# First tile's projections from raw input: fp32 products on gain-scaled weights, rstd applied to their outputs

**Profile.** How to read it: one execution, slowest core, us unless ns; L and a number is a source line. 1 busy time by engine, 2 the same in 40 slices (tenths; PEclk the granted TensorE clock), 3 DMA queues, 4 the chain that set the end, 5 groups by cost and what they waited for, 6 DMA issues and landing times.

```text
span 595.9 us, 10872 instructions
## 1 busy us (share of the span) xinstructions
PE 540.7 (91%) x4060; PEld 494.8 (83%) x4060; DVE 425.6 (71%) x837; ACT 305.3 (51%) x732; POOL 304.1 (51%) x281
## 2 busy tenths in 40 slices
PE   0899999999896799889999998899999999899992
PEld 0899999999856799888999997687778778579992
DVE  4889998999998967897578021756876877873144
ACT  6766265385476874655335325355445355537220
POOL 4778778898899750774629731101300301416034
PEclk9899999999999799999999999999999999999997
DMA  7423223223305310350224232030030040121003
GB/s 253 127 71 109 76 74 96 83 56 94 91 1 145 118 52 2 105 149 11 55 88 125 87 88 60 6 86 19 2 91 19 0 127 20 53 54 54 1 30 122
DMA packets 31397, 43.17 MB, mean 72 GB/s; under 512 B 5840, under 2 KB 21744, under 8 KB 31344
## 3 DMA queue, kind: packets, MB, share of 16 engines
q1 hardware_dynamic: 31344, 42.47, 24.3%
HBM read 37.25 MB, written 3.10 MB: 68 GB/s over the span
## 4 chain that ended last, share of the span: by engine, by line
PE 56%; DVE 22%; POOL 7%; issue 7%; ACT 4%; SPq 3%; DMA 2%; POOLq 0%; DVEq 0%; ACTq 0%
PE ps L462 14%; PE ps L464 13%; PE ps L463 13%; DVE ps L1029 8%; POOL part L1386 4%; PE ps L1754 4%; PE ps L1795 3%; PE ps L1775 3%; ACT probs L866 1%; DVE probs L1280 1%; POOL rtop_lo L453 1%; DVE ps L956 1%; POOL rlow_lo L453 1%; DVE rowmax L1253 1%; SPq L518 1%
## 5 line engine op out<-in xcount | busy, mean ns | idle before, releaser
L453 POOL TENSOR_TENSOR rlow_lo<-stage,rlow_hi 128x384 fp32r<-128x384 f32 (+2 forms) x88 | 97.8, 1128 | 194.8 <-ACT rlow_hi L447 194.7
L462 PE MATMUL ps<-act_hi,rlow_hi 128*128 128x272 f32 (+1 forms) x368 | 110.1, 299 | 14.1 <-issue 6.6
L1029 DVE SCALAR_TENSOR_TENSOR ps<-v,vecs,ps 128x574 f32<-128x574 f32 x162 | 118.3, 812 | 0.0
L462 PE MATMUL ps<-act_hi,rtop_hi 128*128 128x272 f32 x384 | 111.9, 291 | 3.0 <-DVE v L1000 1.7
L464 PE MATMUL ps<-act_hi,rtop_lo 128*128 128x272 f32 x384 | 111.1, 289 | 0.0
L463 PE MATMUL ps<-act_lo,rtop_hi 128*128 128x272 f32 x384 | 110.5, 288 | 0.0
L464 PE MATMUL ps<-act_hi,rlow_lo 128*128 128x272 f32 (+1 forms) x368 | 108.3, 294 | 0.0
L463 PE MATMUL ps<-act_lo,rlow_hi 128*128 128x272 f32 (+1 forms) x368 | 108.2, 294 | 0.0
L462 PEld LDWEIGHTS ps<-act_hi,rlow_hi 128*128 128x128 f32 (+1 forms) x368 | 70.7, 192 | 16.4 <-issue 8.8
L462 PEld LDWEIGHTS ps<-act_hi,rtop_hi 128*128 128x128 f32 x384 | 72.2, 188 | 4.0 <-POOL rtop_lo L453 2.0
L453 POOL TENSOR_TENSOR rtop_lo<-stage,rtop_hi 128x384 fp32r<-128x384 f32 (+1 forms) x56 | 64.1, 1169 | 22.1 <-ACT rtop_hi L447 22.1
(11 more groups left out here) (191 smaller groups left out, 1223.6 us busy)
## 6 DMA issues: line engine op xcount, KB each, us to landing
stage<-w_in SPq DMA_DIRECT2D x64, 192.0 KB, 2.6
stage<-w_bi SPq DMA_DIRECT2D x24, 256.0 KB, 2.7
stage<-w_ao SPq DMA_DIRECT2D x16, 256.0 KB, 3.1
stage<-w_bo SPq DMA_DIRECT2D x16, 256.0 KB, 2.7
stage<-w_qb SPq DMA_DIRECT2D x16, 192.0 KB, 2.6
xT<-x_t SPq DMA_DIRECT2D x4, 544.0 KB, 5.4
y_out<-xT SPq DMA_DIRECT2D x16, 136.0 KB, 1.8
stage<-w_kb SPq DMA_DIRECT2D x8, 256.0 KB, 2.6
```

The lines of the kernel that those rows point to most:

```text
L453: nc.gpsimd.tensor_tensor(l, stage[:, u % STAGES, 0:unit_cols(u)], h.bitcast(F32), ALU.subtract).then_inc(lo_done, 1)
L462: nc.tensor.matmul(out, wh, xh, start=start, stop=False)
L1029: ins = nc.vector.scalar_tensor_tensor(out=dst, in0=src, scalar=tap, in1=dst, op0=ALU.mult, op1=ALU.add)
```

**Timings so far.**

| what | value |
|---|---|
| time, median of 3 runs | 595.7 us (595.44 to 597.51) |
| span of the profiled execution | 595.9 us |
| PE busy | 540.7 us (91%) |
| DVE busy | 425.6 us (71%) |
| ACT busy | 305.3 us (51%) |
| POOL busy | 304.1 us (51%) |
| chain that ended last, by engine | PE 56%, DVE 22%, POOL 7%, issue 7%, ACT 4% |

**Task.**

```python
u = rmsnorm(h, g_pre[layer])            # x * rsqrt(mean(x*x) + eps) * g
a, gl, z = jnp.split(u @ w_in, 3, axis=-1)
v = a * jax.nn.sigmoid(gl)
vp = jnp.concatenate([buf, v], axis=1)
y = depthwise_conv(vp, w_dw) + b_dw     # causal, 31 taps
y = jax.nn.silu(layernorm(y, g_ln, b_ln))
out = (y * jax.nn.silu(z)) @ w_out
...                                     # residual, then a latent-attention layer
```

**Modification.** The first channel tile (t = 0, 1, 2) is multiplied in plain fp32: the raw weights times the norm's vector (made by VectorE and GpSimd into zs, which is free at that time) on the raw xT, with no split of either. rstd of a position is a column factor, so it is applied to the products: VectorE multiplies the gate in PSUM ahead of the sigmoid, the sigmoid's output (for the value), and z when it is evacuated. Units 0 to 7 are no longer split. u for the later tiles is still made, but in y (SBUF) in place of PSUM, and its rests are taken mostly by GpSimd. The loads are issued in another order.

```diff
+SPLIT_FROM = KD
+GAIN_DVE, GAIN_POOL = (0, 1, 4, 5, 6, 7), (2, 3)
+U_LO_DVE = (9, 11, 13, 15)
+XSTAT1_AT = 6
+Z0_AT = 8
...
+        def gained(u):
+            return zs[:, u, 0:unit_cols(u)]
+        def gain_unit(u):
+            return dict(out=gained(u), in0=stage[:, u % STAGES, 0:unit_cols(u)], scalar1=vecs[:, V_PRE0 + u:V_PRE0 + u + 1],
+                        scalar2=None, op0=ALU.mult)
+        def wait_gained(eng, u):
+            if u in GAIN_DVE:
+                eng.wait_ge(gain_dve, GAIN_DVE.index(u) + 1)
+            else:
+                eng.wait_ge(gain_pool, GAIN_POOL.index(u) + 1)
...
+            load_x(0)
             sp.dma_start(vecs[:], vecs_d).then_inc(vecs_in, 16)
-            for u in range(2, 8):
+            load(0)
+            load_x(1)
+            load(1)
+            load(2)
+            load(3)
+            load_x(2)
+            load(4)
+            load_x(3)
+            for u in range(5, 8):
...
-            for n in range(4):
-                xsquare(n)
-            hi(act, 0)
-            hi(act, 1)
-            xsquare(4)
-            xsquare(5)
-            sqrt_of(N_IN, 0)
-            xsquare(6)
-            xsquare(7)
-            hi(act, 2)
-            hi(act, 3)
-            for n in range(2 * KD):
+            def u_hi(n):
                 b, k = divmod(n, KD)
                 act.wait_ge(u_full, n + 1)
-                nc.scalar.activation(act_hi[:, k, blk(b)], ps[:, 6 + n % 2, 0:HB], ACT.Copy).then_inc(uhi_done, 1)
-                if n < 4:
-                    hi(act, 4 + n)
-                if n >= KD:
+                nc.scalar.activation(act_hi[:, k, blk(b)], y[:, k, blk(b)], ACT.Copy).then_inc(uhi_done, 1)
+            def rstd_copy(b):
+                act.wait_ge(rstd_done, N_IN + b + 1)
+                nc.scalar.activation(ps[:, 4 + b, 0:HB], rstd_b[:, blk(b)], ACT.Copy).then_inc(rstd_put, 1)
+            for n in range(5):
+                xsquare(n)
+            sqrt_of(N_IN, 0)
+            for n in range(5, 8):
+                xsquare(n)
+            rstd_copy(0)
+            for n in range(KD):
+                u_hi(n)
+            sqrt_of(N_IN + 1, 1)
+            load_table(ACT.Sigmoid)
+            rstd_copy(1)
+            hi(act, SPLIT_FROM)
+            for n in range(KD, 2 * KD):
+                u_hi(n)
+                if n > KD:
                     hi(act, n)
-                if n == 6:
-                    sqrt_of(N_IN + 1, 1)
-                    load_table(ACT.Sigmoid)
...
-                    act.wait_ge(mt_done, 3 * j + 1)
-                    if j >= 1:
+                    if j:
+                        act.wait_ge(mt_done, 3 * j + 1)
                         act.wait_ge(v_done, j)
+                    else:
+                        act.wait_ge(gl_scaled, NB)
...
+            def gain(u):
+                dve.wait_ge(stage_in[u % STAGES], 16 * (u // STAGES + 1))
+                nc.vector.tensor_scalar(**gain_unit(u)).then_inc(gain_dve, 1)
+            dve.wait_ge(vecs_in, 16)
+            gain(0)
+            fold(y[:, 0:2, blk(0)], y[:, 2:4, blk(0)], xsq_done, 2, xsum_done)
+            gain(1)
+            fold(y[:, 0:2, blk(0)], y[:, 4:6, blk(0)], xsq_done, 3, xsum_done, 1)
+            fold(y[:, 0:2, blk(0)], y[:, 6:8, blk(0)], xsq_done, 4, xsum_done, 2)
             fold(y[:, 0, blk(0)], y[:, 1, blk(0)], xsq_done, 4, xsum_done, 3)
+            gain(4)
             dve.wait_ge(xstat_done, 1)
             variance(N_IN, ps[:, 4, 0:HB], D, 0)
-            inverse(N_IN, None, 0)
+            gain(5)
+            inverse(N_IN, rstd_b, 0)
+            gain(6)
+            gain(7)
+            def scaled_input(n):
+                b, k = divmod(n, KD)
+                if n == KD:
+                    dve.wait_ge(xsum1_done, 4)
+                nc.vector.scalar_tensor_tensor(out=y[:, k, blk(b)], in0=xT[:, k, blk(b)],
+                                               scalar=vecs[:, V_PRE0 + k:V_PRE0 + k + 1],
+                                               in1=stat(N_IN + b), op0=ALU.mult, op1=ALU.mult).then_inc(u_full, 1)
             def u_split(n):
                 b, k = divmod(n, KD)
                 dve.wait_ge(uhi_done, n + 1)
-                nc.vector.tensor_tensor(act_lo[:, k, blk(b)], ps[:, 6 + n % 2, 0:HB], act_hi[:, k, blk(b)].bitcast(F32),
-                                        ALU.subtract).then_inc(u_lo, 1)
-            dve.wait_ge(vecs_in, 16)
-            for n in range(2 * KD):
-                b, k = divmod(n, KD)
-                if n == 5:
-                    dve.wait_ge(xstat_done, 2)
-                    variance(N_IN + 1, ps[:, 5, 0:HB], D, 1)
-                if n == KD:
-                    inverse(N_IN + 1, None, 1)
-                if n >= 2:
-                    dve.wait_ge(u_lo, n - 1)
-                nc.vector.scalar_tensor_tensor(out=ps[:, 6 + n % 2, 0:HB], in0=xT[:, k, blk(b)],
-                                               scalar=vecs[:, V_PRE0 + k:V_PRE0 + k + 1],
-                                               in1=stat(N_IN + b), op0=ALU.mult, op1=ALU.mult).then_inc(u_full, 1)
-                if n:
+                nc.vector.tensor_tensor(act_lo[:, k, blk(b)], y[:, k, blk(b)], act_hi[:, k, blk(b)].bitcast(F32),
+                                        ALU.subtract).then_inc(u_lo_dve, 1)
+            dve.wait_ge(rstd_put, 1)
+            for n in range(KD):
+                scaled_input(n)
+            dve.wait_ge(xstat_done, 2)
+            variance(N_IN + 1, ps[:, 5, 0:HB], D, 1)
+            inverse(N_IN + 1, rstd_b, 1)
+            dve.wait_ge(mt_done, 1)
+            for b in range(NB):
+                nc.vector.tensor_tensor(half_of(0, b), half_of(0, b), rstd_b[:, blk(b)], ALU.mult).then_inc(gl_scaled, 1)
+            dve.wait_ge(rstd_put, NB)
+            for n in range(KD, 2 * KD):
+                scaled_input(n)
+                if n - 1 in U_LO_DVE:
                     u_split(n - 1)
-            u_split(2 * KD - 1)
+            if 2 * KD - 1 in U_LO_DVE:
+                u_split(2 * KD - 1)
+            dve.wait_ge(sig_done, 1)
+            for b in range(NB):
+                at = link(nc.vector.tensor_tensor(sig[:, blk(b)], sig[:, blk(b)], stat(N_IN + b), ALU.mult))
+            dve.wait_ge(dve_self, at)
+            def gate_out0():
+                dve.wait_ge(mt_done, 3)
+                nc.vector.tensor_tensor(zs[:, 0, blk(0)], half_of(0, 0), rstd_b[:, blk(0)], ALU.mult)
+                nc.vector.tensor_tensor(zs[:, 0, blk(1)], half_of(0, 1), rstd_b[:, blk(1)], ALU.mult).then_inc(z0_evac, 1)
...
+                    if j == 0 and w == Z0_AT:
+                        gate_out0()
...
-            for u in range(2 * KD):
-                lo(pool, u)
-                if u in (1, 2):
-                    xfold1(2 * u - 1)
-                    xfold1(2 * u)
+            def u_rest(n):
+                b, k = divmod(n, KD)
+                pool.wait_ge(uhi_done, n + 1)
+                nc.gpsimd.tensor_tensor(act_lo[:, k, blk(b)], y[:, k, blk(b)], act_hi[:, k, blk(b)].bitcast(F32),
+                                        ALU.subtract).then_inc(u_lo, 1)
+            pool.wait_ge(vecs_in, 16)
+            for u in GAIN_POOL:
+                pool.wait_ge(stage_in[u % STAGES], 16 * (u // STAGES + 1))
+                nc.gpsimd.tensor_scalar(**gain_unit(u)).then_inc(gain_pool, 1)
+            for i in range(1, 5):
+                xfold1(i)
+            for n in range(KD):
+                u_rest(n)
+            for k in range(KD):
+                lo(pool, SPLIT_FROM + k)
+                if KD + k not in U_LO_DVE:
+                    u_rest(KD + k)
...
+            def raw(t, b, k):
+                return nc.tensor.matmul(half_of(t % 2, b), gained(k)[:, P * t:P * t + P], xT[:, k, blk(b)],
+                                        start=k == 0, stop=k == KD - 1)
+            def first_tile():
+                for k in range(KD):
+                    wait_gained(pe, k)
+                    if k % (KD // 2) == 0:
+                        pe.wait_ge(x_in[2 * k // KD], 16)
+                    for t in range(2):
+                        raw(t, 0, k)
+                    if k == KD // 2 - 1:
+                        xstat(0)
+                for t in range(2):
+                    for k in range(KD):
+                        if t == 0 and k % (KD // 2) == 0:
+                            pe.wait_ge(x_in[2 + 2 * k // KD], 16)
+                        last = raw(t, 1, k)
+                        if t == 0 and k == XSTAT1_AT:
+                            xstat(1)
+                    last.then_inc(mt_done, 1)
+                pe.wait_ge(sig_done, 1)
+                for k in range(KD):
+                    for b in range(NB):
+                        last = raw(2, b, k)
+                last.then_inc(mt_done, 1)
             for j in range(KD):
-                if j == 0:
-                    for b in range(NB):
-                        for k in range(KD):
-                            if b == 0:
```

(69 more changed lines are left out.)

**Predicted.** VectorE and TensorE, both full from 33 us, were taken as the bound. With z losing 3 us and regaining 2, and VectorE losing 0.9, the second v comes 1 us later, passed on to the end: 597 us, 593.3 to 600.5.

**After the run.** The edit cost 1.2% of the run time.

| | before | after |
|---|---|---|
| time, median | 595.74 us (595.44 to 597.51, 4 runs) | 603.4 us (602.18 to 604.87, 4 runs) |
| ratio, 95% interval | | 1.0119 [1.0101, 1.0137] |
| span of the profiled execution | 595.9 us | 600.4 us |
| PE busy | 540.7 us | 544.5 us |
| DVE busy | 425.6 us | 426.9 us |

The kernel became slower by 1.2%, some 7.1 us by the ratio (the medians lie 7.7 us apart). The timeline of the changed kernel from 22 to 59 us answers to the earlier trace rows: start and length in us, engine, instruction, in brackets the idle time before it and what ended it. The rows stand by engine: TensorE, ScalarE, VectorE.

What follows compares the result with a forecast made beforehand.

Steps and rivals of the forecast that it cites:

- the order on ScalarE: ScalarE's program keeps the casts of u's second half and units 8 to 15 ahead of the first sigmoid; earlier gain not cashed.
- The bound: From 33 us VectorE (the taps) and TensorE are both full, and both end the first convolution tile together.
- The fp32 products: First tile on TensorE: 0.45 us for 272 columns against 0.37 split; TensorE can start some 8 us sooner.
- The second rstd: Second half's rstd, with waits for the first half's statistics between the products: about 24 us; end of gate tile at 25.
- The casts: ScalarE's casts ahead of the first sigmoid: expected from 24.5 to 30.5 or 31.5 us.
- 2 regained by the earlier start: The z tile on TensorE: 2 us regained by starting earlier, against 3 us lost at the low clock.
- VectorE's new work: Two new VectorE products with rstd before the first v, 0.7 us; two evacuations of z, 0.9 us lost.
- The pause and the clock: TensorE idles 6 to 8 us before z; z at the low clock takes 7.3 plus about 1.7 us, against 6.0.
- What counts: When the first sigmoid ends and how long TensorE then needs until the second v; first v 0 to 1 us sooner.
- The other side: Statistics come earlier and the first sigmoid ends by 28 us, saving up to 4 us: 592 us.

**Why the prediction was wrong.**

The forecast was 597 us with a range of 593.3 to 600.5, from a second v (the gated value of the second channel tile) that comes 1 us later; the kernel took 603.4 us, and the second v came 6.08 us later. The main cause of the loss is that the first tile's sigmoid stands behind sixteen casts (roundings to hi) in ScalarE's program while TensorE, now done early, has nothing else to do: it idles 7.6 us, makes z at the low clock, and stays about 6 us late for the following tiles. With the sigmoid taken ahead of the casts, and nothing else changed, the ratio to the kernel before fell from 1.0119 to 1.0021. The second cause is that the second half's rstd is ready 3.5 us later than before: with its statistics taken earlier, alone, the ratio was 1.0078, and with both edits 1.0004 [0.9987, 1.0021]. The prediction had named the order on ScalarE and the pause; it had their place in time wrong, and so a sign in its sum.

- **The bound.** The prediction said that VectorE and TensorE are both full from 33 us on and that both reach the second v together. That was right, and after the change they did so again: TensorE is through with z 5.8 us later (the next tile's first product at 45.24 against 39.46 us) and the second v starts 6.08 us later.
- **The fp32 products.** The price, 0.45 us for 272 columns, was right: from the first product of z to the next tile's first the sixteen took 7.24 us at the full clock, in a run in which TensorE didn't pause. Before, in the split form, that was 6.12 us, so they cost 1.1 us more in that tile; with them unchanged the loss went away, so they weren't its cause. TensorE's first product also came 7.9 us sooner, as forecast (6.90 against 14.84 us).
- **The second rstd: the step that failed first.** The prediction put it at "about 24 us"; it was ready at 26.94 us. The prediction saw that the first half's statistics come between products, but not how the new program delays those of the second half: ScalarE waited 3.09 us at the first half's square root with three squares of the second half behind it, GpSimd had added these up at 21.38 us, and TensorE took their sum only behind seven more products, at 23.49 us. From there to rstd it took 3.45 us. The program puts that sum one product ahead of the gate's end, which was forecast for 25 us, so 24 us for rstd did not fit the prediction's own numbers. With squares and sum both moved forward the second rstd came at 23.96 us, that is, when the prediction had it.
- **The casts.** They were expected from 24.5 to 30.5 or 31.5 us, 6 to 7 us long; they ran from 27.31 to 35.18 us, 7.9 us. So the sigmoid started at 35.20 us, and "2 regained by the earlier start", said of z, had the wrong sign: z started at 35.85 instead of 33.34 us, 2.5 us later. That sign is 4.5 us of the error: 2.8 us from the later start of the casts, the rest from their length.
- **VectorE's new work.** Two new products with rstd between the sigmoid and the first v were priced at 0.7 us and took 0.79; the two for z were priced at 0.9 and took 0.78. The pair for the gate, ahead of the sigmoid, 0.80 us, stood in no term of the sum.
- **The pause and the clock.** Right in kind and nearly in size: 6 to 8 us of idle time were forecast and 7.62 measured, 9.0 us for z and 9.75 measured. With sixteen idle products in the pause z took 7.60 us and the ratio fell to 1.0063. The low clock, which is a part of the main cause and not a cause beside it, is thus 2.15 us of the 6.08, and by the times between a quarter and two thirds of the loss.
- **What counts.** The prediction watched the first v ("the first v comes 0 to 1 us sooner"); it came 3.3 us later (36.65 against 33.32 us). But with the sigmoid taken forward the first v came later still (37.23 us), and with VectorE's order changed too it came at 29.51 us with no gain. What counted was when TensorE could go on to z, because its lateness reaches, two tiles on, ScalarE's evacuation of the third z (75.86 us before, 81.83 after, 75.34 with the sigmoid ahead), and through GpSimd's taps VectorE. Wherever VectorE's 2.5 us wait for these taps stayed, the fifth v is late by what that evacuation is late: 5.98 and 5.97 us after the change, 3.39 and 3.37 with TensorE kept busy, 3.94 and 3.92 with the earlier statistics, 6.84 and 6.81 with VectorE's four splits given to GpSimd.
- **The other side.** That the sigmoid could end by 28 us was named as the way to be faster, to 592 us, which the stated range left out. With the edit that puts the sigmoid at 28.2 to 28.8 us the kernel wasn't faster: VectorE's new products and the later rstd were left.

Left open are why the median of the kernel with both edits shows none of the 2.2 us by which its traced execution leads the kernel before at the fifth v, and how much of the loss arises behind the fifth v, where the traced pair made up 1.5 us.

**What to carry to other kernels.**

When a change lets one engine be done early, follow the program order of the engine that it waits for next: an early result is worth nothing while the one instruction that consumes it stands behind a loop of others, and the idle engine can pay a second time at the low clock, as here 2.15 us for z. Look for the time at which the full engine is released to its following tile, not for the time at which one visible product appears. And when products no longer wait for statistics, see what places the statistics now: here they went behind the very products that had been freed from them.

**What the runs showed of the hardware.**

**Two SBUF sources on VectorE while GpSimd works.** Before the change the split of u took 0.43 us on VectorE with one source in PSUM, with GpSimd busy beside it from 24.86 to 32.66 us. With both in SBUF the four splits of the changed kernel took 0.83 to 1.21 us (view of the source line: shortest, median and longest in ns, then the first and last start):

```profile
L1034 DVE TENSOR_TENSOR act_lo<-y,act_hi x4: 834/968/1207, 29.1 to 34.8; 128x272 fp32r<-128x272 f32 x4
```

GpSimd was busy through all of the stretch from 28.2 to 35.8 us. An addition of two SBUF sources of the same size took 442 ns in the kernel before, begun at 8.58 us, nearly all of it before GpSimd's first split at 8.91 us, so the two sources alone aren't slow. The scaling of the weights by the norm's vector has one tensor source in SBUF, and one of its six instances took 1495 ns against a median of 420, at 17.7 us, while GpSimd was folding squares:

```profile
L1005 DVE TENSOR_SCALAR zs<-stage,vecs x6: 412/420/1495, 6.4 to 17.7; 128x384 f32<-128x384 f32 x6
```

The Trainium skill says, in "SBUF — State Buffer", section "Who interferes with whom", that a VectorE instruction with two SBUF inputs contends with a GpSimd instruction that reads SBUF, that `tensor_scalar` in a two-port mode can do so too, and that the loser blocks. The rows agree, though none of them shows which mode an instruction ran in. The four splits cost nothing that the times show: with them given to GpSimd the ratio to the kernel before was 1.0111, against 1.0119. The slow scaling held TensorE up for 0.23 us at 19.26 us, ahead of the second half's statistics.

**The clock after a pause.** z started at the 1.2 GHz level (granted clock 0.50 over its first 3.7 and 5.1 us) both after an idle time of 7.62 us, in the changed kernel, and after one of 5.28 us, with the statistics taken earlier, and the shorter pause was the dearer one: z took 9.75 and 10.64 us. With TensorE busy through the pause the clock stayed at the 2.4 GHz level (1.00) and z took 7.60 us. The Trainium skill says in "TensorE: Matmul & The Clock Gate", section "HAM oscillation — how this bites in real kernels", that a wait between bursts of products can send the clock back to half rate, so that the next burst starts cold. The rows agree; why the pauses cost differently no run here shows.
